# Moving one 16-byte buffer into the shared SBUF area and shifting the buffers behind it by 32 or 64 bytes

**Profiler page.** One profiled execution on the slowest core, in us unless ns is written; L12 is line 12 of the kernel. 1 busy time (PEld: TensorE's weight loads), 2 busy tenths in 40 slices (PEclk: granted clock), 3 DMA queues, 4 the chain that ended last, 5 costly groups with the idle time before them and its releaser, 6 DMA issues.

```text
span 2409.8 us, 29863 instructions
## 1 busy us (share of the span) xinstructions
PE 2297.7 (95%) x11514; PEld 1824.3 (76%) x11514; DVE 1407.7 (58%) x2253; ACT 900.5 (37%) x1536; POOL 514.0 (21%) x385
## 2 busy tenths in 40 slices
PE   7989799999999998889999999999999989999998
PEld 5655577888877875658888888888776567888887
DVE  5475648888667456664575565543635774534435
ACT  4244533232333224773422222222422684423232
POOL 2332214222312210001322111211120001322221
PEclk9999899999999999999999999999999999999999
DMA  4211016555421221011233333331122012322321
GB/s 162 88 62 54 27 35 236 188 191 204 168 69 57 93 96 38 18 36 36 80 127 132 126 132 128 123 102 65 55 93 80 32 44 70 100 89 96 109 88 53
DMA packets 76248, 227.69 MB, mean 94 GB/s; under 512 B 9151, under 2 KB 12608, under 8 KB 76108
## 3 DMA queue, kind: packets, MB, share of 16 engines
q1 hardware_dynamic: 70928, 216.69, 26.4%
q0 software_dynamic: 1856, 6.07, 0.7%
q10 hardware_dynamic: 3324, 3.02, 0.4%
HBM read 220.99 MB, written 4.76 MB: 94 GB/s over the span
## 4 chain that ended last, share of the span: by engine, by line
PE 52%; DVE 2%; ACT 2%; issue 1%; POOL 0%; DVEq 0%; ACTq 0%; POOLq 0%
PE psum L685 23%; PE psum L949 18%; PE psum L654 2%; PE psum L1256 2%; PE psum L1287 1%; PE psum L1271 1%; PE psum L1145 1%; PE psum L603 0%; PE psum L1210 0%; PE psum L1104 0%; PE psum L1223 0%; ACT normed_in L2230 0%; DVE mla_probT L2127 0%; PE psum L620 0%; DVE mla_stat L2116 0%
## 5 line engine op out<-in xcount | busy, mean ns | idle before, releaser
L685 PE MATMUL psum<-mix_split,weight_split 128*128 128x512 f32 (+1 forms) x3456 | 696.7, 363 | 2.3 <-POOL weight_split L2747 1.3
L685 PEld LDWEIGHTS psum<-mix_split,weight_split 128*128 128x128 f32 x3456 | 587.3, 188 | 108.3 <-POOL weight_split L2747 1.7
L949 PE MATMUL psum<-hidden,weight_split 128*128 128x512 f32 (+1 forms) x3072 | 618.1, 362 | 0.6 <-DVE residual L1740 0.6
L949 PEld LDWEIGHTS psum<-hidden,weight_split 128*128 128x128 f32 x3072 | 521.0, 188 | 94.2 <-DVE weight_split L1366 1.0
L2197 ACT CAST weight_split<-weight_ring 128x1024 fp32r<-128x1024 f32 x269 | 277.2, 1042 | 293.2 <-PE psum L949 221.3
L2747 POOL TENSOR_TENSOR weight_split<-weight_ring,weight_split 128x1024 fp32r<-128x1024 f32 x89 | 232.5, 2612 | 594.7 <-ACT weight_split L2197 594.1
L1725 DVE TENSOR_TENSOR hidden<-hidden_tmp,hidden 128x512 fp32r<-128x512 f32 (+1 forms) x128 | 156.2, 1240 | 300.4 <-POOL hidden_tmp L2868 300.4
L1366 DVE TENSOR_TENSOR weight_split<-weight_ring,weight_split 128x1024 fp32r<-128x1024 f32 x180 | 231.6, 1289 | 39.9 <-ACT weight_split L2197 39.9
L2868 POOL TENSOR_TENSOR hidden_tmp<-hidden_tmp 128x512 f32<-128x512 f32 (+1 forms) x128 | 127.6, 1007 | 594.1 <-ACT hidden L2450 593.9
L2446 ACT ACTIVATE hidden_tmp<-psum 128x512 f32<-128x512 f32 (+1 forms) x128 | 69.1, 540 | 478.5 <-PE psum L685 477.4
L1742 DVE SCALAR_TENSOR_TENSOR residual<-psum,modulation,residual 128x512 f32<-128x512 f32 x192 | 119.9, 657 | 151.9 <-PE psum L949 151.9
(11 more groups left out here) (317 smaller groups left out, 2479.4 us busy)
## 6 DMA issues: line engine op xcount, KB each, us to landing
weight_ring<-in_w_mlp SPq DMA_DIRECT2D x128, 512.0 KB, 3.7
weight_ring<-in_w_ff SPq DMA_DIRECT2D x64, 512.0 KB, 4.4
mod_ring<-in_w_mod SPq DMA_DIRECT2D x48, 512.0 KB, 3.5
late_ring<-in_w_mod SPq DMA_DIRECT2D x96, 256.0 KB, 3.4
weight_ring<-in_w_in SPq DMA_DIRECT2D x45, 512.0 KB, 3.5
weight_ring<-in_w_out SPq DMA_DIRECT2D x24, 512.0 KB, 3.4
weight_ring<-in_tables SPq DMA_DIRECT2D x13, 512.0 KB, 3.4
weight_ring<-in_w_v SPq DMA_DIRECT2D x8, 512.0 KB, 3.8
```

Of the source, the lines that this page charges most:

```text
L685: m = pe.matmul(psum[:, b + r, 0:hi - lo], w[:, part_w, :], x[:, part_x, k, lo:hi], start=k == 0 and part_w + part_x == 0, stop=k == KT - ...
L949: mm = pe.matmul(psum[:, b + r, 0:hi - lo], w[:, part_w, :], G[:, part_x, f % (2 * GROUP), lo:hi], start=jj == 0 and part_w + part_x == 0, ...
```

**Timings so far.**

| | value |
|---|---|
| median of 3 runs | 2421.54 us (2411.61 to 2424.3) |
| profiled execution | 2411.61 us, its span 2409.8 us |
| granted TensorE clock, mean | 0.984 |
| PE matmul busy | 2297.7 us, 95% of the span |
| PE weight load busy | 1824.3 us, 76% |
| VectorE busy | 1407.7 us, 58% |
| ScalarE busy | 900.5 us, 37% |
| GpSimd busy | 514.0 us, 21% |
| DMA | 227.69 MB, 94 GB/s |

**Task.**

```python
def hyena_filters(L, w1, b1, freq, w2, b2, w3):
    ...
    k = jnp.concatenate([h_fwd, jnp.zeros((1, HYENA_W), f32), h_bwd[:0:-1]], axis=0)
    return k / jnp.sum(jnp.abs(k), axis=0, keepdims=True)

def heads_out(att, p, hy, w_out):
    f = fourier_mix(p[..., OFF_F:OFF_H])
    hz = hyena_mix(p[..., OFF_H:], *hy)
    return jnp.concatenate([att, f, hz], axis=-1) @ w_out

# second block, for each layer l
hx = modulate(rms_norm(x, norm1_g[l]), sh1, sc1)
px = hx @ w_in[l]
...
x = x + g1 * heads_out(att_x, px, hy, w_out[l])
x = x + g2 * sq_relu_mlp(modulate(rms_norm(x, norm2_g[l]), sh2, sc2), w_mlp1[l], w_mlp2[l])
```

**Modification.**

`filter_norms` moves from the kept buffers into the arena, at offset 18432, and the buffers that began there (`fourier_in`, `conv_out`, `normed_in`, `spectrum_odd`, `spectrum_tmp`, `q_heads`, `k_heads`, `mla_prob`, `mla_probT`) move up by 32 bytes inside the arena. The arena's start is no longer rounded up to a multiple of 128. So the small tables (`rel_bias` to `fw3`) lie 32 bytes lower, the arena starts at 118080, 64 bytes lower than before and still a multiple of 64, and the nine buffers named lie 32 bytes lower than before, no longer at multiples of 64. No instruction, wait, loop or shape is changed.

```diff
-        norms = keep("filter_norms", [P, 2, 2])
...
-        arena = free_at[0] + 127 & ~127
+        arena = free_at[0]
...
-        FU = place("fourier_in", [P, 2, T2], 18432)
-        U = place("conv_out", [P, 6, T2], 24576)
-        HS_2 = place("normed_in", [P, 2, KT, T2], 43008, F32R)
+        norms = place("filter_norms", [P, 2, 2], 18432)
+        FU = place("fourier_in", [P, 2, T2], 18464)
+        U = place("conv_out", [P, 6, T2], 24608)
+        HS_2 = place("normed_in", [P, 2, KT, T2], 43040, F32R)
...
-        OC = place("spectrum_odd", [P, 2, 512], 18432)
-        PW = place("spectrum_tmp", [P, 512], 22528)
+        OC = place("spectrum_odd", [P, 2, 512], 18464)
+        PW = place("spectrum_tmp", [P, 512], 22560)
...
-        QH = place("q_heads", [P, 3, T2], 18432)
+        QH = place("q_heads", [P, 3, T2], 18464)
...
-        KH = place("k_heads", [P, 3, T2], 27648)
-        mla_p = place("mla_prob", [P, 3, T2], 36864)
-        mla_pt = place("mla_probT", [P, 2, 2, T2 // P, 2 * P], 46080, F32R)
+        KH = place("k_heads", [P, 3, T2], 27680)
+        mla_p = place("mla_prob", [P, 3, T2], 36896)
+        mla_pt = place("mla_probT", [P, 2, 2, T2 // P, 2 * P], 46112, F32R)
```

**Effect.** Change in run time: +1.2%.

The changed kernel took 2449.64 us (median of 6 runs, 2448.2 to 2450.66) against 2421.91 us (2411.61 to 2424.3). The ratio is 1.0117 with a 95% interval of 1.0103 to 1.0133: slower by about 28 us. The number of instructions is the same, 29863. Nine further executions of the changed kernel took 2443.14 to 2450.64 us.

A forecast was written before the change was run, and what follows sets the result against it. The prediction took TensorE to bound the kernel, busy in 95% of the span. With 0 us removed and 0 us added, it forecast the median before, 2420 us, with a range of 2408 to 2431 us.

The forecast's parts named there:

- TensorE bounds the kernel: Whole kernel: TensorE's matmuls are busy in 95% of the span and carry almost all of the chain that ended last.
- a mere shift of addresses can only act through its rate: Whole kernel: no instruction, transfer or wait changes, so time moves only if instructions on or near TensorE's path change rate.
- an arena shifted by 64 bytes: Arena buffers: the arena moves by 64 bytes and keeps starts at multiples of 64; no time was added for this.
- the sum of 0 us added: All shifted groups: each expected at its old mean, so 0 us removed and 0 us added.
- two groups of plain f32 matmuls: TensorE on spectrum_in_cos, 32 bytes off, and on the aligned weight ring against latents: both 592 ns for 512 columns.
- no row of its own covered fp32r: Stated gap: the rows do not cover an fp32r moving operand 32 bytes off; their matmuls are plain f32.
- strongest opposing case: normed_in, mla_probT: 33 64-byte units per row, not 32; about 8 us, about 2430 us; slower by over 0.5%: 0.08.

**Why the prediction was wrong.**

The prediction forecast 2420 us and no change; the kernel took 2449.64 us against 2421.91.

**The cause of the measured outcome** is that dropping the round-up of the arena's start moved the streamed activations 64 bytes closer to the split weights. In the fp32r products of the MLPs TensorE then starts a 512-column matmul every 233 ns instead of every 227 ns on average, busy 100% of the time and at the full granted clock in both. In the stretch from 440 to 640 us of the span it finishes 858 matmuls instead of 884. With the rounding alone put back, and everything else of the change left in, there were 884 again and the kernel took 2411.04 us.

**That TensorE bounds the kernel, and that a mere shift of addresses can only act through its rate**, was right. Its busy time rose by 38.9 us and the span by 38.7 us (2409.8 to 2448.5), while VectorE, ScalarE and GpSimd changed by 0.7 us at most.

**The step that failed: that an arena shifted by 64 bytes, whose buffers still start at multiples of 64, leaves their matmuls alone.** From it came the sum of 0 us added; the products on `mix_split` and `hidden` alone added 32.3 us of TensorE's time. The prediction looked at each operand's start by itself. What counts for a 512-column matmul is the distance between its two operands, the streamed activations and the stationary weights. With the whole of SBUF 64 bytes up in the changed kernel, so that the activations lay exactly where the fast kernel has them but the weights didn't, the kernel took 2447.94 us at 233 ns. With both 64 bytes past a multiple of 128 it was back at 227 ns and 2421.86 us. With the arena alone 64, 128 and 192 bytes up it was 229, 232 to 233 and 233 ns, and 2431.24, 2440.92 and 2450.08 us; +192 repeats the change's -64, so the distance counts modulo 256 as far as the eight kernels measured tell.

**The evidence it was built on was of another kind of matmul.** It took two groups of plain f32 matmuls, at 592 ns for one, as a sign that TensorE doesn't mind where an operand starts. Those kept their 592 ns in the changed kernel too, even L1104, whose `latents` in the arena moved against the `weight_ring`. They start every 429 ns for 512 columns, an fp32r matmul every 227 ns. The prediction did say that no row of its own covered fp32r, yet it priced that gap only for the buffers that left a multiple of 64. The wide fp32r groups on `mix_split` and `hidden`, 1315 us of TensorE's 2298 us, were left out of it, so its range ended at 2431 us, 19 us short.

**Its strongest opposing case**, one more 64-byte unit per row in `normed_in` and `mla_probT` for about 8 us, had the direction and the engine right, and the wrong buffers. With their 32-byte shift in place and the rounding back nothing was lost in sum: the kernel took 2411.04 us and its profiled span was 2409.8 us, as before. In that kernel TensorE's products on `normed_in` fell from 218.75 to 216.95 us, and those on `mla_probT` and `weight_split` rose from a mean of 297 to 306 ns, 39.2 to 40.9 us, so the shift does move these rates, by a us or two each way. In the changed kernel TensorE's busy time on `normed_in` went from 218.75 to 220.07 us. Its matmuls on `mla_probT` and `weight_split` went from 297 to 309 ns, 2.2 us of busy time in all. From the first `k_heads` product to the end of the last `mla_probT` product the two attention stages went from 167.1 to 167.7 us and from 123.3 to 124.4 us, 1.7 us together.

**Two sizes, 28 us and 39 us.** Medians differ by 27.7 us and the two profiled executions by 38.7 us. Without this the numbers can't be squared: the runs of the kernel before gather at two values, in one series 3 at 2409 to 2415 us and 12 at 2420 to 2425 us (another series of seven has one run between them, 2416.87 us), and its profile is of a 2411.61 us run. What the two values differ by is likely the second block's first MLP, where 512- and 256-column matmuls alternate. At distance 0 its pairs ran at 347 ns in the profile before (532.8 us for the MLP), and at 353 ns in the kernel with both operands 64 up (543.0 us, in a run whose 512-only MLPs were as fast as ever, 350.9 and 348.5 us). That is 10.2 us between two kernels of the same distance, and about the gap between the two values. The profile before shows both rates at distance 0 in itself: in the in-projections, on `normed_in`, some tiles run at 347 ns for a pair and others at 353 ns. That its slower runs have 353 ns in the first MLP of the second block is inferred, since none of them was profiled. At distance 192 the pairs of this MLP ran at 353 ns in all three profiles. The fifteen executions of the changed kernel lie between 2443.1 and 2450.7 us, without two separate values; what its lower ones did otherwise isn't known, as none of them was profiled.

**Not settled** is what makes the distance count. A weight load runs beside nearly every matmul (188 ns each, 165.6 of 200 us busy), so that the two reads meet in the same part of the memory is a natural guess; no run here changed the weight loads alone. The Trainium skill, "TensorE: Matmul & The Clock Gate", section "Step-by-step: what each phase is for", says that TensorE has two independent read ports and that loading the next weights does not steal read bandwidth from the running matmul. If the guess holds, that is not so for fp32r to the last 3%: the rate here depends on where the two operands lie relative to each other, and on that the measurement decides. The Trainium skill's "SBUF — State Buffer", section "SBUF: two separate sides", says that TensorE never waits for another engine's accesses; the trace agrees, with 884 matmuls in 200 us whether VectorE was busy for 176 us or for 79.

**What to carry to other kernels.**

Where TensorE streams fp32r back to back, an allocation is part of the tuning: keep the streamed and the stationary buffers at one distance modulo 256 (0 was the best of 0, 64, 128 and 192 here), and round the start of an area explicitly instead of letting it follow the size of what stands before it. Read the rate as the number of matmuls in a stretch in which TensorE is 100% busy; the busy share alone (95% in both kernels) hides a loss of 3%. Evidence that an address is harmless holds for the kind of matmul that it comes from, and for both operands at once.

**What the runs showed of the hardware that was not expected.**

- fp32r matmuls of 128x512 with a weight load before each start every 227, 229, 232 to 233 and 233 ns on average at a distance of 0, 64, 128 and 192 bytes modulo 256 between the operands. At 0 and 192 the mean was the same with VectorE busy 176 of 200 us and 79 of 200 us. Plain f32 ones stay at 429 ns (592 ns each in the records).
- Alternating 512- and 256-column matmuls have rates of 347 ns (the profile before) and 353 ns (both operands 64 bytes up) for a pair at the same distance 0; each kernel ran through the whole MLP at one of them. What picks it wasn't found; the two kernels differ in that all addresses of one are 64 bytes higher, but the kernel before shows two values by itself.
- The kernel with the rounding put back ran its four repeats at 2407.7 to 2414.0 us, at the kernel before's lower value each time. The 32-byte shift of the nine buffers doesn't explain this alone. The kernel with both operands 64 bytes up has it too and took 2418.9 to 2423.0 us, with 353 ns for a pair in the second block's first MLP. On `normed_in` itself, pairs ran at 347 ns in both of these kernels, where the kernel before has some tiles at 347 and some at 353 ns.
